# Attention heads of a transformer's second block in groups of four instead of two

## The diff under test

The heads go in four groups of four. The four score banks of a group are `sc0`, `sc1`, `acc2` and `acc3`, filled at one go. The values of the four heads go into one bank, taken from the two of the transposes, and ScalarE and VectorE read it with one instruction each (512 columns instead of 256). Each of the 16 gate tiles now stands alone between two steps of the heads; before they stood two together in most places. The late column transposes are split: two behind the second group's scores, one behind the first group's values. Arithmetic and bytes are the same.

```diff
-        def head_fills(b, heads):
-            plan = []
-            for i, hd in enumerate(heads):
-                e = {}
-                e["sc"] = (i % 2, *b.fill(("sc", i % 2), value(b, "score_seen", i + 1)))
-                e["tp"] = next_tp(b, value(b, "probT_ready", i + 1))
-                if i % 2 == 0:
-                    pair = b.mark("pair")
-                    bank = 2 + (i // 2) % 2
-                    _, before = b.fill(("acc", bank), (s["pair_lo"], pair))
-                    e["o"] = (bank, b.mark(f"acc_full{bank}"), before)
-                    e["pair"] = pair
-                else:
-                    e["o"] = plan[-1]["o"]
-                    e["pair"] = plan[-1]["pair"]
-                plan.append(e)
-                if i == 1:
-                    late = [(f, heads_fill(b)) for f in FILLS2[LATE2:]]
+        def quad_fills(b):
+
+            plan, late = [], {}
+            for q in range(QUADS):
+                f = {}
+                for i in range(4 * q, 4 * q + 4):
+                    kind, bank = SCORE_BANKS[i % 4]
+                    full = sc_full if kind == "sc" else acc_full
+                    k, before = b.fill((kind, bank), value(b, "score_seen", i + 1))
+                    k = k if kind == "sc" else b.mark(f"acc_full{bank}")
+                    f["sc", i] = (sc if kind == "sc" else acc)[bank], full[bank], k, before
+                plan.append(f)
+            for q in range(QUADS):
+                for i in range(4 * q, 4 * q + 4):
+                    plan[q]["tp", i] = next_tp(b, value(b, "probT_ready", i + 1))
+                if q == 0:
+                    late[0] = [(j, heads_fill(b)) for j in FILLS2[LATE2:LATE2 + 2]]
+                pair = b.mark("pair")
+                plan[q]["o"] = (*next_tp(b, (s["pair_lo"], pair)), pair)
+                if q == 0:
+                    late[1] = [(j, heads_fill(b)) for j in FILLS2[LATE2 + 2:]]
             return plan, late
-        def pe_pairs(pe, b, heads, after_scores, beside, turn_late):
-
-
-            fills, late = head_fills(b, heads)
-
-            def scores(i):
-                wait(pe, value(b, "heads_t", 4 if i < NA else 7))
-                for j in (i, i + 1):
-                    wait(pe, fills[j]["sc"][2])
-                for t in range(T):
-                    for j in (i, i + 1):
-                        hd, bank = heads[j], fills[j]["sc"][0]
-                        rows = slice(hd["half"] * HD, (hd["half"] + 1) * HD)
-                        mm = nc.tensor.matmul(sc[bank][:, t * S:(t + 1) * S], hT2[rows, hd["q"], t * P:(t + 1) * P],
-                                              kT2[rows, hd["k"], :], start=True, stop=True)
-                        if t == T - 1:
-                            mm.then_inc(sc_full[bank], 1)
+        def pe_quads(pe, b, heads, gate, turn_late):
+
+
+            fills, late = quad_fills(b)
+
+            def scores(q):
+                wait(pe, value(b, "heads_t", 4 if 4 * q < NA else 7))
+                for i in range(4 * q, 4 * q + 4):
+                    wait(pe, fills[q]["sc", i][3])
+                for i in range(4 * q, 4 * q + 4, 2):
+                    for t in range(T):
+                        for j in (i, i + 1):
+                            hd = heads[j]
+                            bank, full, _, _ = fills[q]["sc", j]
+                            rows = slice(hd["half"] * HD, (hd["half"] + 1) * HD)
+                            mm = nc.tensor.matmul(bank[:, t * S:(t + 1) * S], hT2[rows, hd["q"], t * P:(t + 1) * P],
+                                                  kT2[rows, hd["k"], :], start=True, stop=True)
+                            if t == T - 1:
+                                mm.then_inc(full, 1)
...
-            def values(i):
-                bank, _, before = fills[i]["o"]
-                wait(pe, value(b, "probT_ready", i + 2))
-                if i == 0:
+            def values(q):
+                bank, _, before, _ = fills[q]["o"]
+                wait(pe, value(b, "probT_ready", 4 * q + 4))
+                if q == 0:
                     wait(pe, value(b, "z_act", len(G2)))
                     wait(pe, value(b, "z_dve", len(G2)))
                 wait(pe, before)
-                for k in range(T):
-                    for j in range(2):
-                        v = heads[i + j]["v"]
-                        mm = nc.tensor.matmul(acc[bank][j * HD:(j + 1) * HD, 0:S], z2[:, k, v:v + HD],
-                                              probT2[i // 2 % 2][:, (2 * j + k) * S:(2 * j + k + 1) * S], start=k == 0,
-                                              stop=k == T - 1)
-                mm.then_inc(acc_full[bank], 1)
-
-            for i in range(0, PROBS, 2):
-                scores(i)
-                after_scores(i)
-            for i in range(0, len(heads), 2):
-                turn(i)
-                turn(i + 1)
-                if i + PROBS < len(heads):
-                    scores(i + PROBS)
-                if i >= 2:
-                    values(i - 2)
-                beside(i)
-                if i == 0:
-                    turn_late(late)
-            values(len(heads) - 2)
+                for i in range(4 * q, 4 * q + 4, 2):
+                    to = tp[bank][:, i // 2 % 2 * S:(i // 2 % 2 + 1) * S]
+                    for k in range(T):
+                        for j in range(2):
+                            v = heads[i + j]["v"]
+                            mm = nc.tensor.matmul(to[j * HD:(j + 1) * HD, :], z2[:, k, v:v + HD],
+                                                  probT2[i // 2 % 2][:, (2 * j + k) * S:(2 * j + k + 1) * S],
+                                                  start=k == 0, stop=k == T - 1)
+                mm.then_inc(tp_full[bank], 1)
+
+            scores(0)
+            gate()
+            gate()
+            for q in range(QUADS):
+                last = q == QUADS - 1
+                turn(4 * q)
+                turn(4 * q + 1)
+                gate()
+                turn(4 * q + 2)
+                turn(4 * q + 3)
+                gate()
+                if not last:
+                    scores(q + 1)
+                if q == 0:
+                    turn_late(late[0])
+                if not last:
+                    gate()
+                values(q)
+                if q == 0:
+                    turn_late(late[1])
+                if not last:
+                    gate()
...
-        GATE_TILES = {i: 2 if i < N2 - PROBS else 1 for i in range(0, N2, 2)}
+        QUADS = N2 // 4
+        SCORE_BANKS = (("sc", 0), ("sc", 1), ("acc", 2), ("acc", 3))
...
-                    pe.wait_ge(s["pair_lo"], b.at("pair") - (SC if i == 0 else 0))
+                    pe.wait_ge(s["pair_lo"], b.at("pair") - (QUADS // 2 if i == 0 else 0))
...
-            def pair(i):
-                bank, k, _ = hf[i]["o"]
-                act.wait_ge(acc_full[bank], k)
-                nc.scalar.activation(act_b[:, HEADS2[i]["chunk"], 0, :], acc[bank][:, 0:S], ACT.Copy)\
-                    .then_inc(s["pair_hi"], 1)
+            def pairs(q):
+                bank, k, _, _ = qf[q]["o"]
+                act.wait_ge(tp_full[bank], k)
+                c = HEADS2[4 * q]["chunk"]
+                nc.scalar.activation(act_b[:, c:c + 2, 0, :], tp[bank][:, :].rearrange("p (c s) -> p c s", s=S),
+                                     ACT.Copy).then_inc(s["pair_hi"], 1)
...
-            for i in range(0, PROBS, 2):
-                exps(i)
-                exps(i + 1)
+            exps(0)
+            exps(1)
+            split_next()
+            gate_part()
+            exps(2)
+            exps(3)
+            split_next()
+            gate_part()
+            for q in range(QUADS):
+                last = q == QUADS - 1
+                copy(4 * q)
+                copy(4 * q + 1)
                 split_next()
                 gate_part()
-            for i in range(0, N2, 2):
-                copy(i)
-                copy(i + 1)
-                if i >= 2:
-                    pair(i - 2)
-                for j in range(2):
-                    if j < GATE_TILES[i]:
-                        split_next()
-                    if i + PROBS < N2:
-                        exps(i + PROBS + j)
-                    if j < GATE_TILES[i]:
-                        gate_part()
-                if i == 0:
-                    copies(late)
-            pair(N2 - 2)
+                copy(4 * q + 2)
+                copy(4 * q + 3)
+                split_next()
+                gate_part()
+                if not last:
+                    exps(4 * q + 4)
+                if q == 0:
+                    copies(late[0])
+                if not last:
+                    exps(4 * q + 5)
+                    split_next()
+                    gate_part()
+                pairs(q)
+                if not last:
+                    exps(4 * q + 6)
+                if q == 0:
+                    copies(late[1])
+                if not last:
```

(68 more changed lines are left out.)

## The program it belongs to

```python
x = x + 0.5 * swiglu(rms_norm_2(x, ffn1_norm[l]), ffn1_w_gate[l], ffn1_w_up[l], ffn1_w_down[l])
z = rms_norm_2(x, mix_norm[l]) @ w_in[l]
qa, ka, va, qs, ks_, vs, zg = jnp.split(z, splits, axis=-1)
...
o_na = neighbourhood_attention(qa, ka, va, na_rpb[l])
...
o_sw = sliding_window_gqa(qs, ks_, vs, t5_bias, sw_sink[l])
g = jax.nn.sigmoid((zg + b_gate[l]).astype(jnp.float32)).astype(x.dtype)
g = g.reshape(B, S, N_BRANCHES, D)
merged = g[:, :, 0] * (o_na @ w_branch_na[l]) + g[:, :, 1] * (o_sw @ w_branch_sw[l])
x = x + merged @ w_out[l]
x = x + 0.5 * swiglu(rms_norm_2(x, ffn2_norm[l]), ffn2_w_gate[l], ffn2_w_up[l], ffn2_w_down[l])
```

## Baseline

| what | number |
| --- | --- |
| median of three runs | 1696.99 us |
| span of the profiled execution | 1695.1 us |
| TensorE (PE) busy | 1669.9 us, 99% |
| VectorE (DVE), ScalarE (ACT) busy | 73%, 59% |
| heads of the first of the two layers | 845.79 to about 919.65 us |
| mean length there: `first` L2005, two for each head | 480 ns with the T5 bias, 420 ns with the other |
| `exps` L1870, two for each head | 498 ns and a read of 189 ns that overlaps what follows |
| `seconds` L2022, two for each head | 373 ns |
| ACT high part L381, DVE low part L390, one unit | 1055 ns, 1220 ns |
| ACT copy of the turned probabilities L1877 | 588 ns |
| PE busy, DVE busy, ACT busy from 874 to 892 us | 18.00, 13.28, 13.21 us |

### Its profile

The page is one execution under the profiler, slowest core; times in us unless marked ns, Lnnn a source line. Parts: engine busy times, 40 slices in busy tenths (PEclk is TensorE's granted clock), DMA queues, the critical chain, the costliest instruction groups (busy, mean ns, idle before and its releaser), DMA issues.

```text
span 1695.1 us, 25641 instructions
## 1 busy us (share of the span) xinstructions
PE 1669.9 (99%) x9966; PEld 1448.0 (85%) x9966; DVE 1235.2 (73%) x1985; ACT 992.3 (59%) x1664; POOL 186.5 (11%) x170
## 2 busy tenths in 40 slices
PE   7999999999999999999999999999999999999999
PEld 5788888878888888888878988888888887898888
DVE  7777765767776568776776877767786677778874
ACT  5676654567665455554576655545554467755542
POOL 2621000162100000000511000000000231100000
PEclk9999999999999999999999999999999999999999
DMA  7625565542656555556523555555555642445553
GB/s 284 196 101 194 192 208 193 216 141 101 243 192 207 193 197 189 185 201 253 191 100 131 193 177 196 198 201 195 179 196 202 246 172 103 147 175 198 197 200 125
DMA packets 62024, 313.99 MB, mean 185 GB/s; under 512 B 22686, under 2 KB 24354, under 8 KB 25295
## 3 DMA queue, kind: packets, MB, share of 16 engines
q1 hardware_dynamic: 60382, 303.93, 50.5%
q0 software_dynamic: 1232, 4.22, 0.8%
q10 hardware_dynamic: 288, 4.19, 0.7%
HBM read 311.25 MB, written 7.36 MB: 188 GB/s over the span
## 4 chain that ended last, share of the span: by engine, by line
PE 90%; ACT 5%; DVE 3%; issue 1%; DMA 0%; SPq 0%; DVEq 0%; ACTq 0%
PE acc L415 45%; PE acc L417 23%; PE acc L404 4%; PE acc L405 4%; PE acc L406 4%; ACT w_hi L381 2%; DVE w_lo L390 1%; PE acc L424 1%; PE acc L426 1%; PE acc L425 1%; PE acc L821 1%; PE tp L807 1%; PE sc L796 1%; ACT work L846 1%; PE acc L571 0%
## 5 line engine op out<-in xcount | busy, mean ns | idle before, releaser
L390 DVE TENSOR_TENSOR w_lo<-raw,w_hi 128x1024 fp32r<-128x1024 f32 (+1 forms) x564 | 680.1, 1213 | 278.5 <-ACT w_hi L381 276.8
L381 ACT ACTIVATE w_hi<-raw 128x1024 fp32r<-128x1024 f32 (+1 forms) x564 | 583.4, 1038 | 187.4 <-PE acc L417 120.4
L415 PE MATMUL acc<-act_a,w_hi 128*128 128x512 f32 x1440 | 505.8, 396 | 1.2 <-DVE w_lo L390 1.2
L415 PE MATMUL acc<-hidden,w_hi 128*128 128x512 f32 x1216 | 421.8, 392 | 0.0
L417 PE MATMUL acc<-act_a,w_lo 128*128 128x256 f32 x1440 | 401.7, 279 | 0.0
L417 PE MATMUL acc<-hidden,w_lo 128*128 128x256 f32 x1216 | 339.2, 279 | 0.0
L415 PEld LDWEIGHTS acc<-act_a,w_hi 128*128 128x128 f32 x1440 | 269.8, 187 | 70.1 <-issue 9.2
L417 PEld LDWEIGHTS acc<-act_a,w_lo 128*128 128x128 f32 x1440 | 271.4, 188 | 0.1
L415 PEld LDWEIGHTS acc<-hidden,w_hi 128*128 128x128 f32 x1216 | 227.6, 187 | 51.0
L589 ACT COPY part<-acc 128x256 f32<-128x256 f32 x272 | 101.4, 373 | 282.9 <-PE acc L417 281.9
L415 PE MATMUL acc<-act_b,w_hi 128*128 128x512 f32 x688 | 239.4, 392 | 0.0
(11 more groups left out here) (224 smaller groups left out, 2056.4 us busy)
## 6 DMA issues: line engine op xcount, KB each, us to landing
raw<-in_slabs SPq DMA_DIRECT2D x282, 1024.0 KB, 4.8
na_skew<-in_rpb SPq DMA_DIRECT2D x32, 128.0 KB
na_bias<-na_skew ACTq DMA_DIRECT2D x2, 2048.0 KB, 8.4
t_skew<-t_by_distance POOLq DMA_DIRECT2D x2, 1024.0 KB, 13.8
t_bias<-t_skew POOLq DMA_DIRECT2D x1, 2048.0 KB, 10.6
x_res<-in_x SPq DMA_DIRECT2D x1, 1024.0 KB, 4.9
out_x<-x_res SPq DMA_DIRECT2D x8, 128.0 KB, 4.8
prow<-in_prow SPq DMA_DIRECT2D x1, 518.0 KB
```

The source lines that it names most:

```text
L381: nc.scalar.activation(w_hi[u % RING][:, 0:n], raw[j % RAW][:, (u % 2) * HALF:(u % 2) * HALF + n], ACT.Copy).then_inc(s["unit_hi"], 1)
L390: nc.vector.tensor_tensor(w_lo[u % RING][:, 0:n], raw[j % RAW][:, (u % 2) * HALF:(u % 2) * HALF + n], w_hi[u % RING][:, 0:n].bitcast(F32), ...
L415: nc.tensor.matmul(bank[:, :], wh, src[:, c + i, :, :].rearrange("p i s -> p (i s)"), start=first and i == 0, stop=False, skip_group_check ...
```

## Expected

TensorE was taken to bound the heads. Per layer, 1.6 us of waits and 0.4 of fewer blocks, less 0.2 at the end, gave 1.8; two layers 3.6 us less, 1693.4 us, range 1690.5 to 1698.5.

## On the chip

About level: a run takes 0.48% less time than it did.

The kernel after takes 1688.70 us, the median of four runs (1688.60 to 1688.87), against 1696.63 us before (four runs, 1696.12 to 1697.86). The ratio is 0.9952, with a 95% interval of 0.9939 to 0.9964: 7.9 us or 0.5% faster. That is outside the predicted range of 1690.5 to 1698.5 us, on the fast side.

A forecast was written before the change was run, and what follows sets the result against it.

The forecast's parts named there:

- waits at the start: Start of the heads: earlier first probabilities and spread late transposes remove most of TensorE's waiting, 1.6 us a layer.
- the worth of fewer blocks: In the heads: one block of 16 scores and one of 16 values replace two each, halving switches; 0.4 us a layer.
- TensorE's bare work in a layer: In a layer's heads: head work, 16 gate tiles and ten late transposes need 71.6 us of TensorE, of 73.9 us.
- the parting of gate tiles: In the heads: gate tiles that stood together are parted, set against the halved switches within the 0.4 us a layer.
- One reading of the change: Start of the heads, on VectorE: the first probabilities move ahead of the weight split and the gate sum.
- The cost behind the heads: End of the heads: the last reads of the values, 512 wide, delay the branch products' feed about 0.2 us a layer.
- The way to the other side: Six later groups: less lead makes TensorE wait some 1.5 us each, 1702 us; slower by over 0.2% got 0.14.

## Afterwards

### Why the prediction was wrong

The prediction said: TensorE bounds the heads; its work stays; 2.3 us of a layer are waiting, 1.6 of which go; fewer blocks of scores and values are worth 0.4 us a layer; the wider last reads cost 0.2; in two layers 3.6 us less, 1693.4 us. Measured were 7.9 us less, 1688.7 us against 1696.6. About half of that came from waits at the start of the heads that went, and about half from fewer changes of TensorE between the whole array and a half of it. The forecast had the first nearly right and the second far too small.

**The step that failed: the worth of fewer blocks, 0.4 us a layer, was mis-sized.** It is 2.3 us a layer, and it comes from how often TensorE changes between the whole array and a half of it. Scores use 64 rows, values 64 columns, transposes and gate tiles all of it, and each change costs about 0.2 us. The numbers are these: two pairs of heads, with six changes, took 17.62 us; a group of four, with four changes, takes 17.2; with scores and values moved next to each other, three changes, it took 17.0 us. Counted over a layer, ends included, there were 27 changes before and there are 16 now, and 11 of 0.21 us are the 2.3 us. The heads show the same: with the waits at the start removed, pairs took 71.9 us a layer, and groups of four take 69.5. When scores and values were put on the whole array, so that nothing changes (and each block is twice as long), two pairs took 19.75 us and a group of four 19.82: the gain of the groups was gone. When only TensorE's semaphore waits were moved away from the head of these blocks, the kernel took 1696.6 us, no change. So it isn't the waits.

The Trainium skill has this as a rule, in "TensorEngine Tiling (Array Packing)", section Key Properties: changing the tiling mode, and not just the tile, drains TensorE. By that rule the steady part would shorten by the changes that are saved, and the traces agree: there is a loss at each entry and exit whatever the length of the run between, and none that can be seen between the transposes of the probabilities and gate tiles, which both use the whole array. That the loss is the drain itself, and not another cost of the same change, no run here separates.

How it was misread: the prediction took the scores' 1.06 us and the values' 1.01 us for eight against the transposes' 0.87 as the whole sign of a switch, and halved it. But the cost also stands in the neighbours. The transposes reach the next block 0.97 us on ahead of scores, and 0.79 ahead of a gate tile; ahead of scores on the whole array it was 0.87, so about half of this difference is the change. The first gate multiplication (L415) stands in the chain of waits with 0.43 us behind values on half the array:

```profile
876.56 0.43 PE acc L415
```

Behind values on the whole array, and behind transposes, it stands there with 0.23. The 71.6 us that the prediction took for TensorE's bare work in a layer thus held the changes too. It also charged the parting of gate tiles as new switches. That is right for a tile between scores and values, where taking it away saved 0.2 us a group. A tile between two turns, the transposes of two heads each, costs nothing, since both are on the whole array.

**The waits at the start were in the right place and a little too small.** The prediction counted 1.6 us a layer of waits that go; the trace gives 2.1 (0.88 before the first turn, 0.14 in it, 1.08 around the late column transposes), and all went. With the pairs kept, and only VectorE's order and the places of the late transposes changed, the kernel took 1692.4 us, 4.5 us less than before. A first try with two of these transposes right behind the scores gave only 1.9 us: they then waited 1.2 us for ScalarE to copy out the banks of the first turn. One reading of the change was wrong: the first probabilities do not come ahead of VectorE's weight split. They come ahead of the gate sum, and the passes over the first four heads' scores now stand ahead of the split instead of partly behind it; the scaling of the first heads then starts at 852.47 us instead of 853.96, early enough for the turn at 853.6.

**The cost behind the heads was right**: 0.2 us in the first layer, 25.8 against 25.6 us from ScalarE's last reading to the branch multiplications behind it, and 0.1 in the second.

**The way to the other side did not come.** TensorE was to wait for the third turn of each group, since a group has less lead than pairs two ahead. The prediction estimated 13.3 us for the others against 13.8 us of TensorE's own work, and so half a microsecond of room. The trace shows about that: in the three later groups of the first layer VectorE had scaled the third head 0.8, 0.4 and 0.4 us before its turn. TensorE waits for no engine between 840 and 920 us in the kernel after.

The sum, as measured: 2 x (2.1 + 2.3 - 0.2) = 8.4 us, against 8.1 us between the two profiled spans and 7.9 us between the medians. The share of the starts was run by itself, 4.5 us. The share of the groups is what is left between that run and the kernel after, 3.7 us, and the periods bear it out.

### What to carry to other kernels

Count how often TensorE changes between the whole array, row halves and column halves, and let runs of the same kind meet: here each change saved was worth 0.2 us, as much as two half-array multiplications of 256 columns, and most of it stands in the profile as busy time. Work on the whole array that is put between scores and values costs one change more. Look for it in the starts of blocks, not in the busy share, and look at the neighbours as well. And where a block shares banks with others, ask who empties the bank last: moving it too early changes one wait for another.

### What was not expected of the hardware

- Two float32 multiplications of 256 columns on the two halves of the array run side by side: eight of them take 0.86 us and eight on the whole array 1.73 us. Giving that up made this kernel 15 us longer in pairs and 22 us in fours, although it also did away with the changes. The Trainium skill says in "TensorE: Matmul & The Clock Gate", Part 3, that small multiplications placed on different parts of the array run at the same time; here two halves gave a factor of 2.0.
- The mode changes are invisible as idle time. Of the 8.1 us by which the span fell, 6.1 us had been counted as TensorE busy.
- Moving TensorE's semaphore waits away from the head of its short blocks gained nothing: 1696.6 us against 1697.0.
